# Memory squares of a decoder step moved from GpSimd to ScalarE and VectorE, behind the output projection

## The edit

GpSimd no longer squares and sums the memory. After its squares of the residual, ScalarE squares the eight blocks of `mem_T` through the two buffers `nsq`, and VectorE adds them up in `macc` after its last sum for the cross norm (`square`, `add_square`, already used for the other norms). The matmul with ones moves from behind output block 5 into the second block of the key projection, ahead of its k = 6; Ln and Exp of the memory's norm move from behind ScalarE's square 6 to behind the new squares. VectorE copies the transposed groups 0 and 1 out of PSUM in output block 3 instead of 2, and the groups 2 and 3 in block 4 instead of 3; TensorE issues the transposes where it did. `macc` and `mnr` get other places, and the counts `J` are renumbered.

```diff
--- before.py
+++ after.py
@@ -590,7 +590,7 @@
         att_sums = sb("att_sums", P, N, at=AT["sample_q_wide"] + NP * DB * 32)
         att_square = cut(HB, AW0, SEQ)
         pool_made = sem("pool_made")
-        ATT_SUMS, CONV_X, ML_SUMS, MEM_SUMS = 1, 2, 3, 4
+        ATT_SUMS, CONV_X, ML_SUMS = 1, 2, 3
 
         def att_squares_pool(pool):
 
@@ -1551,8 +1551,6 @@
                 products(1, (xhi, xlo), NP, CHUNKS, (lambda k: None) if j else att_first, (n0 + j) % 2, 0).then_inc(z_ready, 1)
                 if j in (2, 3):
                     mem_turn_tensor(pe, (2 * j - 4, 2 * j - 3))
-                if j == 5:
-                    mem_sums_tensor(pe)
 
         def out_scalar_halves(act):
             for k in range(NP):
@@ -1588,8 +1586,8 @@
                 chain(last)
                 nc.vector.tensor_tensor(XT[:, j], XT[:, j], out_part[:, 1], ALU.add).then_inc(z_taken, 1)
                 split_at(dve, n0 + j + 2 if j + 2 < KB else NB["mk"] + j + 2 - KB)
-                if j in (2, 3):
-                    mem_turn_vector(dve, (2 * j - 4, 2 * j - 3))
+                if j in (3, 4):
+                    mem_turn_vector(dve, (2 * j - 6, 2 * j - 5))
                 if j in (5, 6):
                     for k in range(4 * j - 20, 4 * j - 16):
                         low(dve, mem_T, mhi, mlo, k, NMEM, G_MEM, J["mem"][2])
@@ -1605,7 +1603,7 @@
         mv_tok = cut(HB, BIG + 2048, 2, D)
         mhi = cut(sb("mem_hi", P, KB * NMEM, at=AT["wide"] + 6144, dt=F32R), 0, KB, NMEM)
         mlo = cut(sb("mem_lo", P, KB * NMEM, at=AT["wide"], dt=F32R), 0, KB, NMEM)
-        macc, mem_square, mnr = (cut(HB, 8192 + NMEM * i, NMEM) for i in (0, 1, 1))
+        macc, mnr = cut(SC, 512, NMEM), cut(SC, N + 512, NMEM)
         mem_landed, mem_turned, mkv_turned, mkv_taken = (
             sem(n) for n in ("mem_landed", "mem_turned", "mkv_turned", "mkv_taken"))
 
@@ -1632,20 +1630,8 @@
                 nc.vector.tensor_copy(mem_T[:, 4 * half:4 * half + 4, t * P:(t + 1) * P], PS[:, 6 + g % 2, :].rearrange("p (j n) -> p j n", j=4))\
                     .then_inc(mem_taken, 1)
 
-        def mem_squares_pool(pool):
-
-            chain = chains["pool"]
-            pool.wait_ge(mem_taken, 4)
-            chain(nc.gpsimd.tensor_tensor(macc, mem_T[:, 0], mem_T[:, 0], ALU.mult))
-            for k in range(1, KB):
-                chain(nc.gpsimd.tensor_tensor(mem_square, mem_T[:, k], mem_T[:, k], ALU.mult))
-                last = nc.gpsimd.tensor_tensor(macc, macc, mem_square, ALU.add)
-                if k + 1 < KB:
-                    chain(last)
-            last.then_inc(pool_made, 1)
-
         def mem_sums_tensor(pe):
-            pe.wait_ge(pool_made, MEM_SUMS)
+            pe.wait_ge(sq_summed, J["mem"][0] + KB)
             nc.tensor.matmul(PS[:, 6, 0:NMEM], ONES[:, :], macc, start=True, stop=True).then_inc(bcast_ready, 1)
 
         def mem_rnorm_scalar(act):
@@ -2153,8 +2139,8 @@
             count += blocks
         MCH = ((0, NMEM),)
 
-        J = {"x": (0, 0, 0), "ml": (0, 1, 8), "att": (0, 2, 12), "cross": (0, 4, 24), "mem": (0, 3, 16), "ffn": (8, 5, 32),
-             "final": (16, 6, 40)}
+        J = {"x": (0, 0, 0), "ml": (0, 1, 8), "att": (0, 2, 12), "cross": (0, 4, 24), "mem": (8, 3, 16), "ffn": (16, 5, 32),
+             "final": (24, 6, 40)}
         chains = {}
         px, px_square = cut(HB, BIG, N), cut(HB, BIG + N, N)
         px_ready, x_squared, x_summed = sem("pool_squares"), sem("x_squared"), sem("x_summed")
@@ -2257,7 +2243,8 @@
             win_tensor(pe)
             out_tensor_halves(pe)
             pe.wait_ge(ml_half_taken, KB)
-            proj_tensor(pe, (mhi, mlo), 8, NB["mk"], MCH, before_first=lows(pe, J["mem"][2]))
+            proj_tensor(pe, (mhi, mlo), 8, NB["mk"], MCH, before_first=lows(pe, J["mem"][2]),
+                        before_second=lambda k: mem_sums_tensor(pe) if k == 6 else None)
             proj_tensor(pe, (mhi, mlo), 8, NB["mv2"], MCH)
             c.meet()
             mkv_turn_tensor(pe)
@@ -2318,8 +2305,9 @@
                     act.wait_ge(mem_taken, 4)
                     for i in range(KB):
                         high(mem_T, mhi, i, NMEM, G_MEM)
-                if k == 6:
-                    mem_rnorm_scalar(act)
+            for k in range(KB):
+                square(act, mem_T, k, NMEM, J["mem"][0])
+            mem_rnorm_scalar(act)
             for k in range(KB):
                 high(XT, xhi, k, N, G_CROSS)
             c.meet()
@@ -2399,6 +2387,8 @@
             att_tail_vector(dve)
             out_vector_halves(dve)
             add_square(dve, nacc, KB - 1, N, J["cross"][0])
+            for k in range(KB):
+                add_square(dve, macc, k, NMEM, J["mem"][0])
             dve.wait_ge(rnorm_ready, J["mem"][1] + 1)
             for j in range(2 * KB):
                 split_at(dve, NB["mk"] + j + 2)
@@ -2445,7 +2435,6 @@
                     conv_x_pool(pool)
                 elif name == "mem_proj":
                     ml_squares_pool(pool)
-                    mem_squares_pool(pool)
                 elif name == "kv":
                     q_wide_pool(pool)
                 elif name == "gates":
```

## What the kernel has to compute

```python
def rmsnorm(x, g):
    xf = x.astype(jnp.float32)
    y = xf * lax.rsqrt(jnp.mean(xf * xf, axis=-1, keepdims=True) + RMS_EPS)
    return (y * g.astype(jnp.float32)).astype(x.dtype)

    h1 = x + merge_mixers(att, ml_h, mo, p, x.dtype)     # ends with cat @ w_out
    mem_n = rmsnorm(mem, p['g_mem'])                     # mem: 256 x 1024
    mem_k = heads(mem_n @ p['w_ck'], N_X_HEADS)
    mem_v = heads(mem_n @ p['w_cv'], N_X_HEADS)
    h = tail(h1, mem_k, mem_v, p)                        # cross attention, SwiGLU
```

## Baseline

| | |
|---|---|
| time, median of 3 | 2162.8 us (2158.7 to 2162.95) |
| the profiled execution: time, span | 2162.95 us, 2161.1 us |
| PE busy | 1988.5 us, 92% of the span |
| DVE busy | 961.7 us, 44% |
| ACT busy | 427.2 us, 20% |
| POOL busy | 96.3 us, 4% |
| chain that ended last | PE 82%, DVE 9%, ACT 4%, issue 2%, DMA 1% |

### One profiled run, no edit

One profiled execution on the slowest core, in us unless ns is written; L12 is line 12 of the kernel. 1 busy time (PEld: TensorE's weight loads), 2 busy tenths in 40 slices (PEclk: granted clock), 3 DMA queues, 4 the chain that ended last, 5 costly groups with the idle time before them and its releaser, 6 DMA issues.

```text
span 2161.1 us, 30142 instructions
## 1 busy us (share of the span) xinstructions
PE 1988.5 (92%) x13082; PEld 1869.5 (87%) x13082; DVE 961.7 (44%) x1653; ACT 427.2 (20%) x795; POOL 96.3 (4%) x86
## 2 busy tenths in 40 slices
PE   5998887999887698999987798999999999999997
PEld 5997657999777468998976598999999999999997
DVE  7323673565375446793232134334233423342344
ACT  2003761001211134121033303100010001000126
POOL 3000002000111110200000000000000000000000
PEclk9999999999777699999999999999999999999999
DMA  4314802110253685143031411111111111111112
GB/s 144 111 29 161 298 15 53 39 49 22 74 183 118 237 347 197 40 127 107 20 136 41 175 39 39 49 37 37 53 49 37 37 53 49 36 37 53 44 34 83
DMA packets 165878, 188.55 MB, mean 87 GB/s; under 512 B 15919, under 2 KB 153679, under 8 KB 161050
## 3 DMA queue, kind: packets, MB, share of 16 engines
q1 hardware_dynamic: 164250, 153.70, 21.9%
q10 hardware_dynamic: 1536, 33.56, 4.0%
HBM read 170.46 MB, written 50.33 MB: 102 GB/s over the span
## 4 chain that ended last, share of the span: by engine, by line
PE 82%; DVE 9%; ACT 4%; issue 2%; DMA 1%; SPq 1%; DVEq 0%; ACTq 0%
PE psum L253 64%; PE psum L2039 2%; PE psum L485 2%; PE psum L1711 1%; DVE x_lo L291 1%; PE psum L1297 1%; PE psum L1000 1%; PE psum L509 1%; SPq L1239 1%; PE psum L497 1%; PE psum L990 1%; ACT wide L579 1%; PE psum L1348 1%; DVE weights_lo L210 1%; ACT scratch L1732 1%
## 5 line engine op out<-in xcount | busy, mean ns | idle before, releaser
L253 PE MATMUL psum<-x_lo,weights_hi 128*128 128x384 f32 (+1 forms) x2328 | 517.6, 330 | 0.0
L253 PE MATMUL psum<-x_hi,weights_hi 128*128 128x384 f32 (+1 forms) x2136 | 478.8, 332 | 34.6 <-DVE x_lo L291 24.3
L253 PE MATMUL psum<-x_hi,weights_lo 128*128 128x384 f32 (+1 forms) x2136 | 473.6, 330 | 0.0
L208 DVE CAST weights_hi<-weights_raw 128x1024 fp32r<-128x1024 f32 (+1 forms) x138 | 92.4, 669 | 727.8 <-PE psum L253 717.0
L253 PEld LDWEIGHTS psum<-x_hi,weights_hi 128*128 128x128 f32 x2136 | 367.9, 190 | 39.8 <-issue 27.1
L253 PEld LDWEIGHTS psum<-x_lo,weights_hi 128*128 128x128 f32 x2328 | 401.7, 189 | 0.0
L253 PEld LDWEIGHTS psum<-x_hi,weights_lo 128*128 128x128 f32 x2136 | 367.8, 189 | 0.0
L210 DVE TENSOR_TENSOR weights_lo<-weights_raw,weights_hi 128x1024 fp32r<-128x1024 f32 (+1 forms) x138 | 162.1, 1175 | 4.7
L1955 ACT ACTIVATE scratch<-scratch 128x1088 f32<-128x1088 f32 x22 | 24.5, 1116 | 419.5 <-DVE scratch L1969 419.5
L253 PE MATMUL psum<-hidden_hi,weights_hi 128*128 128x384 f32 (+1 forms) x432 | 95.2, 328 | 0.0
L253 PE MATMUL psum<-hidden_lo,weights_hi 128*128 128x384 f32 (+1 forms) x432 | 95.2, 328 | 0.0
(11 more groups left out here) (341 smaller groups left out, 2429.7 us busy)
## 6 DMA issues: line engine op xcount, KB each, us to landing
weights_raw<-in_w_in_dram SPq DMA_DIRECT2D x28, 512.0 KB, 3.8
work<-in_cache_win_k_dram SPq DMA_DIRECT2D x6, 2048.0 KB, 12.9
work<-in_cache_win_v_dram ACTq DMA_DIRECT2D x6, 2048.0 KB, 12.7
weights_raw<-in_w_gate_dram SPq DMA_DIRECT2D x22, 512.0 KB, 3.8
weights_raw<-in_w_up_dram SPq DMA_DIRECT2D x22, 512.0 KB, 3.7
weights_raw<-in_w_down_dram SPq DMA_DIRECT2D x24, 384.0 KB, 3.4
weights_work<-in_cache_mem_k_dram SPq DMA_DIRECT2D x8, 1024.0 KB, 4.9
work<-in_cache_mem_v_dram SPq DMA_DIRECT2D x8, 1024.0 KB, 11.0
```

Of the source, the lines that this page charges most:

```text
L208: nc.vector.tensor_copy(whi[:, w, 0:nk, :], raw[:, w, 0:nk, :]).then_inc(w_high, 1)
L253: mm = nc.tensor.matmul(PS[:, 3 * s + c, 0:n], w[:, slot, k0 + k], x[part][:, k0 + k, t0:t0 + n], start=(k == 0 and w is whi and part == 0 ...
```

## Measured

New time over old: 1.0065, so slower.

| | before | after |
|---|---|---|
| time, median of 5 | 2162.04 us (2157.56 to 2162.95) | 2176.08 us (2171.85 to 2176.91) |
| ratio, 95% interval | | 1.0065 [1.0051, 1.0081] |
| span of the profiled execution | 2161.1 us | 2174.6 us |
| PE busy | 1988.5 us | 1987.2 us |
| DVE busy | 961.7 us | 963.5 us |

What follows compares the result with a forecast made beforehand. TensorE was taken to bound the kernel around the change, with VectorE having slack in the output projection. Waits of 7.4 and 8.2 us sum to 15.6 us, so 2162.8 becomes 2178.4 us; range 2171 to 2184.

Steps and rivals of the forecast that it cites:

- The wait for the PSUM banks: Output projection, after output block 3: transposes of groups 2 and 3 wait for VectorE's later copies; 7.4 us with slow matmuls.
- TensorE's slow clock: Output projection, behind the transposes' pause: next 16 matmuls at 0.21 us each instead of 0.12, about 1.5 us more.
- The late 1/rms: Key projection: VectorE's split waits for the memory's norm, until about 943.7 instead of 935.5; 8.2 us.
- squares and sums behind VectorE's last cross sum: Before the key projection's split, from 935.55: eight steps of 0.5 us, ScalarE and VectorE in turn; 4.0 us.
- matmul with ones: Key projection, behind the memory's sums: the ones-matmul and its waits, about 0.5 us.
- table loads, Ln and Exp: Key projection, behind the ones-matmul: two table loads, Ln and Exp, 3.50 us as from 920.26 to 923.76.
- Nothing absorbs it: Key projection's stage: VectorE, its loads, then TensorE hang on the late split, so its 8.2 us stay in full.
- strongest rival: Weight loads run ahead, later projection waits shrink, VectorE slack hides the transposes' wait: time stays 2163 us; same 0.05.
- GpSimd's absence buys nothing: Output projection: GpSimd's squares of the memory lie off TensorE's path; removing them, or disturbing VectorE less, gains nothing.

## Looking back

### Why the prediction was right, and which terms were off

The time went from 2162.04 to 2176.08 us, 14.0 us or 0.65% more. The forecast was 15.6 us more, 2178.4 us.

**The main cause.** The change puts two waits on the path, and no engine's extra work matters: TensorE waits in the output projection for PSUM banks that VectorE now empties one block later (7.2 us), and VectorE waits ahead of the weight splits of the key projection for the memory's 1/rms, whose squares, sums, matmul with ones, Ln and Exp now start behind its last cross sum (7.7 us). Each is about half of the loss, and some 2 us come back later. With only the PSUM copies put back one block earlier the kernel took 2168.11 us; with only the squares, sums and 1/rms moved forward into the output projection 2167.78; with both 2161.94, against 2159.48 for the kernel before measured beside them, a ratio of 1.0003 [0.9992, 1.0013] (the medians alone are 1.0011 apart). In that last kernel GpSimd squares no memory either: the choice of engine costs nothing that can be measured, the place in each engine's order costs all of it.

**The wait for the PSUM banks was foreseen at 7.4 us.** The step was that TensorE asks for the banks of transpose groups 0 and 1 after output block 3, while VectorE now empties them in that same block. The trace shows it: the transposes begin 5.6 us behind the block's products, released by VectorE's copy. The forecast had 5.9 us here, since it let the transposes of the kernel before end at 879.5, where their row (878.78, 1.03 us) ends at 879.8. With the copies back, the stretch from the end of the products to the key projection is 7.6 us shorter (48.9 against 56.5). Against the kernel before it is 7.2 us longer, not 7.6, because the matmul with ones (0.43 us) has left that stretch, which the forecast did not take off. With the copies left late but the transposes moved one block later too, the kernel took 2168.86 us, so the copy's own lateness costs nothing that shows.

**Part of it is the clock.** The forecast added 1.5 us to this wait for TensorE's slow clock, from a stretch of 3.36 us behind a pause in the kernel before (15 matmuls from start to start and not 16, which leaves the 1.5 as it is). In the 4.4 us from the start of the transposes the granted clock was 0.51, the 1.2 GHz level. With 30 unused matmuls in the pause it was 1.00, the 2.4 GHz level, in the same place, and the stretch was 1.9 us shorter. The Trainium skill ("TensorE: Matmul & The Clock Gate", Part 1: The HAM clock gate) describes two levels of this clock, set by how busy the engine has lately been; by that rule filling the pause should keep the fast level, and the trace agrees.

**The late 1/rms was foreseen at 8.2 us and cost 7.7.** The mechanism was right, but its parts were mis-sized, and their errors partly cancelled. The three parts of the forecast add to 8.0; for the other 0.2 it gave no term.

- squares and sums behind VectorE's last cross sum: forecast 4.0 us, measured 4.1 (942.78 to 946.88), the seven sums 0.53 us apart from start to start;
- matmul with ones: forecast 0.5 us with its waits, measured 1.3 (946.88 to 948.18), of which the matmul 1.24. It took 0.59 us in the kernel before, with no pause ahead of it; here TensorE had been idle for 4.27 us before it, and in the ten microseconds from 947 the granted clock was 0.50;
- table loads, Ln and Exp: forecast 3.5 us, measured 2.2. The forecast took over the whole chain of the kernel before, with both table loads in it. But the load for Ln needs no data: it ran from 946.28, while the sum was still on its way, and only Ln, the load for Exp and Exp stood behind the sum. The Trainium skill ("ScalarE: Activation LUTs", What ACT_TABLE_LOAD costs) gives about 1283 ns for such a load; both traces show 1.28 us.

**"Nothing absorbs it" held.** From the first split to the transposes behind the value projection it took 49.3 us before and 49.7 after. The kernel before had waited 1.49 us there for a weight load, which the late start did take away; in its place VectorE waited 1.66 us for TensorE, whose blocks ran at the slow clock until about 957. The forecast had named as its strongest rival that the weight loads run ahead in the new pause and the waits for them later shrink by as much. The first half came true: ahead of VectorE's splits the waits for loads fell from 2.5 to 0.6 us over the two projections. The time did not shrink by it, since the waits for TensorE there grew from 0.5 to 2.9 us.

**Where the last 2 us of the forecast went.** By the end of the value projection the traces are 15.4 us apart, close to the 15.6 forecast; that it is so close is in part luck, as errors cancel: 5.9 and 8.2 were too large by 0.3 and 0.5 and the 0.43 was not taken off, while 1.5 was 0.4 too small and the two projections themselves took 0.4 longer. The spans differ by 13.5. The difference lies in the cross attention and the start of the sampled tokens behind it, which the change does not touch; here the two timelines of PE, before and then after:

```profile
1159.12 1.97 PE L1700 MATMUL psum<-ident,scratch 128*128 128x128 f32 x8 [4.41 <-DVE scratch L1769]
1160.88 5.76 PE L1711 MATMUL psum<-scratch,wide 128*128 128x128 f32 x32
```

```profile
1174.64 1.30 PE L1686 MATMUL psum<-ident,scratch 128*128 128x128 f32 x8 [4.41 <-DVE scratch L1755]
1175.74 5.20 PE L1697 MATMUL psum<-scratch,wide 128*128 128x128 f32 x32
```

After the same idle time of 4.41 us the same 40 matmuls took 1.2 us less from start to last end (7.5 against 6.3). The stretch from there to the sampled tokens' score product had a mean granted clock of 0.88 before (1155 to 1197.6) and 0.96 after (1170.5 to 1210.8); its 218 matmuls were busy for 28.5 and 25.8 us. From the start of those transposes to that product it took 38.5 us before and 36.2 after. It took 38.7 with both waits gone, and 36.2 with only the PSUM copies put back and with only the squares moved forward, so one wait alone brings the same gain. With the transposes moved one block later it took 37.1, though the stage began at 1165.08, beside 1165.22 in the kernel with only the squares moved forward. So in every trace in which the work comes later this stage is 1.4 to 2.4 us shorter; why its clock comes out so stays open.

**GpSimd's absence buys nothing, as forecast**, though VectorE did run faster without it. In the kernel before, while GpSimd squared (884.93 to 902.2), the add of 1088 columns at L1582 took 1.69 us where it takes 1.29, and the cast of a weight block 1.10 where it takes 0.69. The timeline of DVE before, while GpSimd squared and, behind the dots, when it was done:

```profile
887.49 1.69 DVE L1582 TENSOR_TENSOR residual_T<-residual_T,wide 128x1088 f32<-128x1088 f32 x1
894.58 1.10 DVE L208 CAST weights_hi<-weights_raw 128x1024 fp32r<-128x1024 f32 x1
...
906.58 0.69 DVE L208 CAST weights_hi<-weights_raw 128x1024 fp32r<-128x1024 f32 x1
912.68 1.29 DVE L1582 TENSOR_TENSOR residual_T<-residual_T,wide 128x1088 f32<-128x1088 f32 x1
```

In the kernel with both waits gone, where GpSimd squares no memory, the two of the same places took 1.29 and 0.69 us.

The Trainium skill ("GPSIMD Engine Reference", 1. Specifications) says that GpSimd shares SBUF interfaces with VectorE and contends with VectorE instructions that run in a 2-port perf mode or have two SBUF inputs. The trace agrees for the add, which has two SBUF inputs; which of the two holds for the cast no run here shows. But VectorE waited for TensorE by 1.9 us or more in each of these output blocks, so what it gained was spent waiting.

### What to carry to other kernels

Work that leaves an engine with time to spare is free only if it is put where the new engine has time to spare as well, and ahead of whoever waits for its result: here eight squares of 256 columns, with their sums and the Ln and Exp behind them, cost 7.7 us at the end of the stage and nothing that can be measured inside the output projection. When a consumer is moved that frees a PSUM bank, look for the next producer of that bank in the other engine's order, and move both or neither. To price a chain that moves, take out what does not depend on the data (a table load) and price the first matmuls behind a new pause at the slow clock, by the rows behind a pause of that kernel.

### What had not been expected of the hardware

How long an idle TensorE keeps its fast clock isn't told by the length of the pause alone. Before the change 1.90 us of idle were followed by matmuls of 256 columns 0.21 us apart (granted clock 0.50 from 933.0 to 936.3). After the change the same block followed 1.91 us of idle, and its matmuls started 0.12 us apart from the second on, with a granted clock of 1.00. The timeline of PE after:

```profile
940.24 0.39 PE L253 MATMUL psum<-mem_hi,weights_hi 128*128 128x256 f32 x1 [1.91 <-DVE weights_lo L210]
940.46 0.28 PE L253 MATMUL psum<-mem_lo,weights_hi 128*128 128x256 f32 x1
940.58 0.29 PE L253 MATMUL psum<-mem_hi,weights_lo 128*128 128x256 f32 x1
```

With only the PSUM copies put back, the pause was again 1.91 us, and the block began at the fast pace but went on 0.21 us apart from its eighth matmul, with a granted clock of 0.50 (932.04 to 935). So the slow stretch behind a short pause, about 1.5 us here, can come at once, later or not at all in the same block of kernels that differ little, and differences of 1 to 2 us between two single traces need not come from the change.
